# Neighbourhood attention: bias rows read by DMA instead of built on chip, a rearranged stage head, a third buffer of probabilities

**Profile.** How to read it: one execution, slowest core, us unless ns; L and a number is a source line. 1 busy time by engine, 2 the same in 40 slices (tenths; PEclk the granted TensorE clock), 3 DMA queues, 4 the chain that set the end, 5 groups by cost and what they waited for, 6 DMA issues and landing times. The chain is left out here.

```text
span 3959.9 us, 48043 instructions
## 1 busy us (share of the span) xinstructions
PE 3876.0 (98%) x18138; PEld 2409.1 (61%) x18138; DVE 1831.3 (46%) x3905; ACT 973.5 (25%) x1837; POOL 935.2 (24%) x992
## 2 busy tenths in 40 slices
PE   8999999999999999999999999999999999999998
PEld 4688997786558568567544565656544444444447
DVE  3227884676243366556476222222556442313134
ACT  4224332333124311155225211111122000000000
POOL 0005774001111111134132112113132122222223
PEclk9999999999999999999999999999999999999999
DMA  5420003111211122141131112123243211111113
GB/s 196 152 90 11 8 9 68 42 48 54 85 67 39 51 67 65 59 150 40 48 109 55 53 41 67 45 71 106 81 146 127 75 33 47 48 43 43 43 48 101
DMA packets 113715, 270.22 MB, mean 68 GB/s; under 512 B 15623, under 2 KB 45177, under 8 KB 112398
## 3 DMA queue, kind: packets, MB, share of 16 engines
q1 hardware_dynamic: 106512, 251.81, 19.3%
q0 software_dynamic: 5920, 13.25, 1.4%
q10 hardware_dynamic: 1056, 2.10, 0.2%
HBM read 218.53 MB, written 50.87 MB: 68 GB/s over the span
## 5 line engine op out<-in xcount | busy, mean ns | idle before, releaser
L452 PE MATMUL upper_banks<-sbuf 128*128 128x512 f32 (+1 forms) x2016 | 771.4, 545 | 1.5 <-issue 1.1
L3358 PE MATMUL upper_banks<-sbuf 128*128 128x512 f32 x1400 | 617.1, 596 | 5.0 <-ACT sbuf L3635 3.5
L452 PEld LDWEIGHTS upper_banks<-sbuf 128*128 128x128 f32 x2016 | 382.4, 190 | 388.7 <-issue 374.7
L3358 PEld LDWEIGHTS upper_banks<-sbuf 128*128 128x128 f32 x1400 | 263.3, 191 | 317.9 <-issue 308.2
L2502 PE MATMUL gla_prod<-sbuf 128*128 128x512 f32 x560 | 247.6, 593 | 0.3 <-DVE sbuf L2534 0.3
L608 DVE TENSOR_TENSOR sbuf<-upper_banks,sbuf 128x512 f32<-128x512 f32 (+1 forms) x140 | 81.9, 585 | 283.2 <-PE upper_banks L452 282.6
L404 POOL TENSOR_TENSOR sbuf<-sbuf 128x512 f32<-128x512 f32 x36 | 47.4, 1316 | 655.0 <-DMA sbuf<-in_w_mlp_out 306.9
L1039 PE MATMUL mla_banks<-sbuf 128*128 128x128 f32 x1344 | 175.9, 278 | 5.6 <-POOL sbuf L878 4.4
L2502 PEld LDWEIGHTS gla_prod<-sbuf 128*128 128x128 f32 x560 | 103.6, 190 | 119.9 <-issue 117.4
L1662 PE MATMUL mls_banks<-sbuf 128*128 128x512 f32 x392 | 175.1, 593 | 0.3 <-DVE sbuf L2079 0.3
L1039 PEld LDWEIGHTS mla_banks<-sbuf 128*128 128x128 f32 x1344 | 162.9, 192 | 10.5 <-POOL sbuf L878 7.3
(11 more groups left out here) (564 smaller groups left out, 6599.1 us busy)
## 6 DMA issues: line engine op xcount, KB each, us to landing
sbuf<-in_l_w_in SPq DMA_DIRECT2D x59, 512.0 KB, 4.0
sbuf<-in_w_in SPq DMA_DIRECT2D x52, 512.0 KB, 4.5
sbuf<-in_w_mlp_out SPq DMA_DIRECT2D x40, 512.0 KB, 3.6
sbuf<-in_w_mlp_in SPq DMA_DIRECT2D x32, 512.0 KB, 3.7
sbuf<-in_l_w_mod SPq DMA_DIRECT2D x24, 512.0 KB, 6.2
scratch_gates<-sbuf SPq DMA_DIRECT2D x48, 256.0 KB, 2.0
sbuf<-in_l_w_mod SPq DMA_DIRECT2D x8, 1024.0 KB, 16.6
sbuf<-in_l_w_out SPq DMA_DIRECT2D x16, 512.0 KB, 3.7
```

Source lines behind the costliest of these rows:

```text
L452: last = nc.tensor.matmul(bank_of(n, c)[:, 0:wd], lw[:, k * P:(k + 1) * P], right_operand(c, base, tw, k, o, wd, to), start=k == 0 and c i ...
L3358: last = nc.tensor.matmul(pb, lw[:, k * P:(k + 1) * P], rhs, start=k == 0 and c in ("P1", "P2", "P5"), stop=k == 3, skip_group_check=True)
```

**Timings so far.**

| what | before |
|---|---|
| median of 3 runs | 3959.82 us (3958.52 to 3967.68) |
| the profiled execution | 3962.81 us, span 3959.9 us |
| TensorE / VectorE / ScalarE / GpSimd busy | 98% / 46% / 25% / 24% |
| mean granted TensorE clock | 0.991 |
| last matmul of GLA starts | 1674.41 us |
| first matmul of the output projection (L4605) starts | 1897.3 us |
| one 512 KB load by the SyncE queue, issue to landing (page, part 6) | 3.6 to 4.5 us for most weights |

**Task.**

```python
# 16 x 64 grid of latent tokens, 8 heads of 64; each token sees 8 rows x 16 columns around it and 256 context keys
s_loc = einsum('bhcd,bhicjd->bhcij', qr, kw) * 64**-0.5 + rpb[h, row distance, column distance]
s_ctx = einsum('bhcd,bhnd->bhcn', qr, k_ctx) * 64**-0.5
p = softmax(concat([s_loc, s_ctx]))
na = einsum(p_loc, v_window) + einsum(p_ctx, v_ctx)
g = head_rmsnorm(gla_out, gla_norm)          # GLA's output is normalised by head
y = concat([g, na]) * silu(z) @ w_out
```

**Patch.**

- The layout of the inputs now holds the bias rows of every query column ready (in_na_bias); bias tiles of a slot are filled by four loads of 128 KB each on the SyncE queue instead of the table and GpSimd's copies. The scale of the scores moves into the eviction of the queries in GLA.
- The queries and keys of the first pair of heads are loaded while GLA still runs (first_in), into a place that GLA leaves free.
- The head loses the table and the four filling products. The first scores come first, gla_sums between the first slots; silu of seven of the eight gate tiles and the square root move into slots 1 and 4.
- A third buffer of probabilities; weigh of slot i-1 now stands ahead of the remaining turns of slot i, and the small products that spread GLA's norm (gates) leave weigh and follow those turns.

```diff
+        first_keys = s.sb("first_keys", [P, NLAT + T])          # in gla_layer
...
+                if n == first_z:
+                    for e in range(NE):
+                        sp.wait_ge(stored[e], 16 * sum(1 for m, i in ev_of.items() if m < n and i % NE == e))
+                    sp.dma_start(first_keys[:, 0:NLAT], nq_dram[0:P, :]).then_inc(first_in, 16)
+                    sp.dma_start(first_keys[:, NLAT:], nk_dram[0:P, :]).then_inc(first_in, 16)
...
-        pr = early[:, 0:3584].rearrange("p (i h t) -> p i h t", i=2, h=2)
+        pr = [early[:, 1792 * i:1792 * i + 1792].rearrange("p (h t) -> p h t", h=2) for i in range(2)] + [U[:, 6:8, NCTX:NCTX + 896]]
...
+            def load_bias(dst, h, e, rr, landed):
+                s0, r0 = NA_FIRST[e]
+                a, d0 = na_rows(s0, r0 + rr)
+                o = NCTX + 64 * a
+                sp.dma_start(dst[64 * rr:64 * rr + 64, o:o + 512], io["na_bias"][:, (16 * h + d0) * 64:(16 * h + d0 + 8) * 64]).then_inc(landed, 16)
...
+            sp.dma_start(zn[:, 0, :], z_dram[4 * P:5 * P, NCTX:T]).then_inc(zn_first, 16)
+            sp.wait_ge(cleared, 1)
+            middle(0)
+            border(0)
+            load_values(0)
+            border(1)
+            sp.wait_ge(cleared, 2)
+            middle(1)
...
-            gla_sums(0)
-            gla_sums(1)
-            for x in range(4):
-                nc.tensor.matmul(banks[:, 5, :], ident[:], osum[:, x, 0:512], start=True, stop=True)
-            pe.wait_ge(hot_in, 64)
-            for b in range(8):
-                table_part(b)
             for i in range(-2, NS + 1):
                 if i + 2 < NS:
                     scores(i + 2)
+                if i == -2:
+                    gla_sums(0)
+                    gla_sums(1)
+                if i >= 1:
+                    weigh(i - 1)
                 if 0 <= i < NS:
                     turn(i, range(2, nb[i]))
-                if i == -2:
-                    gla_sums(2)
-                    gla_sums(3)
-                if i >= 1:
-                    weigh(i - 1)
+                    gates(i)
                 if 0 <= i + 1 < NS:
                     turn(i + 1, range(2))
+                if i in (-1, 0):
+                    gla_sums(3 + i)
...
-            for b in range(8):
-                table_evict(b)
-            for j in range(4):
-                act.wait_ge(zg_in[j], 16)
-                nc.scalar.activation(zg[j], zg[j], ACT.Silu).then_inc(zsil, 1)
-            act.wait_ge(zn_in, 64)
-            for j in range(4):
-                nc.scalar.activation(zn[:, j, :], zn[:, j, :], ACT.Silu)
-            act.wait_ge(osum1, 4)
-            nc.scalar.activation(gcol[:], banks[:, 7, 0:32], ACT.Sqrt, bias=eps, scale=1.0 / P).then_inc(grooted, 1)
+            act.wait_ge(zn_first, 16)
+            nc.scalar.activation(zn[:, 0, :], zn[:, 0, :], ACT.Silu).then_inc(zn_up, 1)
             soft(0)
             for i in range(NS):
                 copy(i)
                 if i + 1 < NS:
                     soft(i + 1)
+                if i == 1:
+                    act.wait_ge(zg_in, 64)
+                    for j in range(4):
+                        last = nc.scalar.activation(zg[j], zg[j], ACT.Silu)
+                    last.then_inc(zsil, 1)
+                if i == 4:
+                    act.wait_ge(zn_in, 48)
+                    for j in range(1, 4):
+                        last = nc.scalar.activation(zn[:, j, :], zn[:, j, :], ACT.Silu)
+                    last.then_inc(zn_up, 1)
+                    act.wait_ge(gcopied, 1)
+                    nc.scalar.activation(gcol[:], gcol[:], ACT.Sqrt, bias=eps, scale=1.0 / P).then_inc(grooted, 1)
...
-                if i >= 2:
-                    dve.wait_ge(trans, first_b[i - 1])
+                if i >= 3:
+                    dve.wait_ge(trans, first_b[i - 2])
```

More of the change, by code:

```diff
@@ L21 @@
 NEG = -1e30
-WORDS = 51200
+WORDS = 53200
 LAT_WEIGHTS = 6256
@@ L2310, with gla_layer @@
 EQ = 384 + QB * QB
-def gla_layer(nc, name, U, H, io, nq_dram, nk_dram, nv_dram, z_dram, h_dram, osum, mod1, gain, rcol, ident):
+NA_SCALE = 64 ** -0.5
+NA_KEYS = 10240
+def gla_layer(nc, name, U, H, io, nq_dram, nk_dram, nv_dram, z_dram, h_dram, osum, mod1, gain, rcol, ident, first_in):
     CH = l1_chunks()
@@ L2330, in gla_layer @@
     ev_of = {n: i for i, n in enumerate(to_dram)}
+    first_z = min(n for n in to_dram if CH[n][4] == "z")
     by_dve = [c[6] in ADDS for c in CH]
@@ L2347, in gla_layer @@
     with Stage(nc, name) as s:
+        next_keys = Memory.top + NA_KEYS
         q, k = s.sb("q", [P, 2, NLAT]), s.sb("k", [P, 2, T])
@@ L2353, in gla_layer @@
         bg = s.sb("bg", [P, 2, 2])
+        dl = s.sb("dl", [P, 4, TT])
+        kd = s.sb("kd", [P, 2, P])
+        s.go_to(next_keys)
+        first_keys = s.sb("first_keys", [P, NLAT + T])
         keep = s.sb("keep", [P, 2, 512])
@@ L2356, in gla_layer @@
         b = s.sb("b", [P, 4, T])
-        dl = s.sb("dl", [P, 4, TT])
         ar = s.sb("ar", [P, 2, 384 + QB * QB])
         ex = s.sb("ex", [P, 2, 640 + QB * QB])
-        kd, kdT = s.sb("kd", [P, 2, P]), s.sb("kdT", [P, 2, P])
+        kdT = s.sb("kdT", [P, 2, P])
         ks = s.sb("ks", [P, 2, QB, P])
@@ L2503, in chunk, with factor @@
             last.then_inc(chunked, 1)
+        def factor(n):
+            return NA_SCALE if CH[n][4] == "nq" else 1.0
         def evict(act, n):
@@ L2512, in evict @@
                     act.wait_ge(dve_out, n_dve[before[-1] + 1])
-                nc.scalar.activation(kept[KEEPS[CH[n][6]]], prod[:, place_of[n], :], ACT.Copy).then_inc(act_out, 1)
+                nc.scalar.activation(kept[KEEPS[CH[n][6]]], prod[:, place_of[n], :], ACT.Copy, scale=factor(n)).then_inc(act_out, 1)
                 return
@@ L2517, in evict @@
             dst, src = dest(n)
-            nc.scalar.activation(dst, src, ACT.Copy).then_inc(act_out, 1)
+            nc.scalar.activation(dst, src, ACT.Copy, scale=factor(n)).then_inc(act_out, 1)
         def add(dve, n):
@@ L2533, in add @@
                     other = other.rearrange("p (a c) -> p a c", c=P)
-            nc.vector.tensor_tensor(dst, src, other, ALU.add).then_inc(dve_out, 1)
+            if CH[n][4] == "nq":
+                nc.vector.scalar_tensor_tensor(out=dst, in0=src, scalar=NA_SCALE, in1=other, op0=ALU.mult, op1=ALU.add).then_inc(dve_out, 1)
+            else:
+                nc.vector.tensor_tensor(dst, src, other, ALU.add).then_inc(dve_out, 1)
         @block.sync
@@ L4223, in na_rows, with na_block @@
     return ws - s0, ws - r + 7
-def na_block(nc, name, U, H, io, nq_dram, nk_dram, nv_dram, z_dram, h_dram, osum, mod1, rcol, ones, ident, eps, banks, ahead, ahead_at, gf, gx):
+def na_block(nc, name, U, H, io, nq_dram, nk_dram, nv_dram, z_dram, h_dram, osum, mod1, rcol, ones, ident, eps, banks, ahead, ahead_at, gf, gx, first_in):
     NU = len(NA_UNITS)
@@ L4250, in na_block @@
         w_next = [Memory.whole[0:P, ahead_at + i * D:ahead_at + (i + 1) * D] for i in range(4)]
-        early = s.sb("early", [P, 10240])
+        early = s.sb("early", [P, NA_KEYS])
         kv = s.sb("kv", [P, 2, 3584])
@@ L4257, in na_block @@
         mx, nm, sums, inv = (s.sb(c, [P, 4]) for c in ("mx", "nm", "sums", "inv"))
-        pr = early[:, 0:3584].rearrange("p (i h t) -> p i h t", i=2, h=2)
+        pr = [early[:, 1792 * i:1792 * i + 1792].rearrange("p (h t) -> p h t", h=2) for i in range(2)] + [U[:, 6:8, NCTX:NCTX + 896]]
         prT = early[:, 3584:7168].rearrange("p (i t q) -> p i t q", i=2, q=P)
         edge = early[:, 7168:10240].rearrange("p (e h t) -> p e h t", e=2, h=2)
-        hot = [early[64 * r:64 * r + 33, 0:4096] for r in range(2)]
-        osq = early[:, 4096:6144].rearrange("p (a t) -> p a t", a=2)
-        table = U[:, :, NCTX:T].rearrange("p h (d k) -> p h d k", k=64)
+        osq = [early[:, 3584 + j * NLAT:3584 + (j + 1) * NLAT] for j in range(3)] + [U[:, 5, NCTX:T]]
         q, k = kv[:, :, 0:NLAT], kv[:, :, NLAT:NLAT + T]
         v = kv[:, :, NLAT + T:].rearrange("p i (j c) -> p i j c", c=P)
-        quarters = lambda a: a.rearrange("p (n t) -> p n t", t=256)
-        zg = [quarters(kv[:, 1, j * NLAT:(j + 1) * NLAT]) for j in range(3)] + [H[:, 0:4, 0:256]]
+        zg = [U[:, j, NCTX:T] for j in range(4)]
         w = [kv[:, j // 3, j % 3 * D:(j % 3 + 1) * D] for j in range(6)] + [early[:, 7168 + j * D:7168 + (j + 1) * D] for j in range(2)]
@@ L4282, in na_block @@
         S = [banks[:, 2 * h:2 * h + 2].rearrange("p b t -> p (b t)") for h in range(2)]
-        hot_in, gl_in, gf_in, zn_in, mem_in = (s.sem(c) for c in ("hot_in", "gl_in", "gf_in", "zn_in", "mem_in"))
-        zg_in = [s.sem(f"zg_in{j}") for j in range(4)]
-        kv_in = [s.sem(f"kv_in{i}") for i in range(2)]
+        gl_in, gf_in, zn_in, mem_in = (s.sem(c) for c in ("gl_in", "gf_in", "zn_in", "mem_in"))
+        zg_in, zn_first = s.sem("zg_in"), s.sem("zn_first")
```

(176 more changed lines are left out.)

4 lines of the change are left out of this document (1 added, 3 removed).

**Effect.** The kernel needs nearly the same time, 0.34% more.

| what | before | after |
|---|---|---|
| median | 3960.83 us (6 runs) | 3974.78 us (6 runs, 3972.98 to 3981.4) |
| ratio to before | | 1.0034, 95% interval 1.0024 to 1.0044 |
| span of the profiled execution | 3959.9 us | 3972.3 us |
| TensorE / VectorE / ScalarE / GpSimd busy | 98 / 46 / 25 / 24% | 97 / 46 / 25 / 22% |
| first exponential of the stage starts | 1711.15 us | 1684.61 us |

The kernel became 0.34% slower. The last three rows say where: the head won 26.5 us, the slots lost 35.4 (221.6 us from the first exponential to the projection instead of 186.15), the projection lost another 5.1 (113.5 us instead of 108.4). Together +14.0 us; what follows differs by less than 2 us.

A forecast was written before the change was run, and what follows sets the result against it. The prediction took TensorE to bound the stage from its first exponential on, the head to set its beginning. Head 26, silus and root -8, recovered waits +2, GLA stores -1: 19 us less, 3941 us, 8 times in 10 between 3929 and 3953.

The forecast's parts named there:

- the slots would go on running back to back: Stage from its first exponential to the output projection: TensorE bounds it, with slots following each other without gaps.
- The third buffer and the earlier value products should recover 2 to 3 us.: Slots: both should win back 2 to 3 us of TensorE's waits; the sum counts 2.
- the first exponential at 1684 to 1686, some 26 us earlier.: Head of the stage: first exponential at 1684 to 1686 us instead of 1711.15, a gain of some 26 us.
- Some 8 us return: Slots: seven silus and the root, with table loads, now stand between exponentials; some 8 us of the gain lost.
- Waiting for stores in GLA may cost a microsecond.: GLA, the stage before: waiting for stores may cost 1 us, counted in the sum.
- The rival that was named, late loads and a cold clock for about 3963 us.: First slots: some 9 MB of loads delay gate or bias tiles, low clock; about 3963 us, no chance of its own.
- The sum of 19 us less, 3941 us.: Whole kernel: 26 - 8 + 2 - 1 = 19 us less, 3941 us; faster by over 0.3% with chance 0.78.

**Why the prediction was wrong.**

**The main cause.** A slot is one pair of heads by 128 queries. The change moved VectorE's copies of a slot's transposed probabilities behind bias_max (bias and row maximum) of the slot two later and behind the outputs of the slot before, and TensorE's value products ahead of the last transposes. The copies free the two banks that the next transposes need, so scores, bias_max, outputs, copy, transposes and the next scores became one circle. Two slots took 13.71 us instead of 11.81, with about 11.2 us of work on TensorE in them. In the whole stage TensorE waited 39.7 us for these copies (0.4 us before). With both loops put back into the old order, and all the rest of the change kept, that wait was 0.7 us and the kernel took 3939.5 us instead of 3974.8. The prediction said that the slots would go on running back to back. It counted TensorE's new order as a gain without following the waits through VectorE, and it does not mention the move on VectorE at all. That is the step that failed.

**"The third buffer and the earlier value products should recover 2 to 3 us."** Wrong for the value products, not shown for the buffer. With both loops in the old order, two buffers took 3941.3 us and three 3939.5, which the runs cannot tell apart, and with two no wait of bias_max for a free buffer shows. Earlier value products cost some 55 us where VectorE has its old order (3995.5 us against 3939.5), and make no difference clear of noise where it has its new one (3974.8 against 3979.0 with TensorE's old order). VectorE's later copies in their turn cost 40 us where TensorE has its old order (3979.0 against 3939.5): each loop is only as good as its fit to the other. VectorE's copies moved ahead of the outputs alone, with TensorE's new order kept, took 3953.8 us: 21 us better than the change as made, still 14 us behind the old pair.

**The head: "the first exponential at 1684 to 1686, some 26 us earlier."** Right in time: 1684.61 us, 26.5 us earlier. Keys loaded during the stage before, no table and no filling products, one bias tile and one silu ahead of the first exponential give that. The path was right only in part. The estimate adds two loads, one bias_max, one silu and one table load; ScalarE also had four squares of GLA's output (3.90 us) and a second table load (1.28 us) ahead of the exponential, and was through with all of it at 1684.44 us, 0.16 us before bias_max released it. That these did not show was luck.

**"Some 8 us return" for silus and root among the exponentials, less some 2 recovered.** About half of that net figure: with the old orders, from the first exponential to the projection took 189.2 us against 186.15 us before, 3.1 us more. This holds everything else that changed in the slots as well; the silus were not measured by themselves.

**"Waiting for stores in GLA may cost a microsecond."** It does not show: GLA's last matmul started at 1674.18 us, against 1674.41 before. In the five other traces with the same GLA it started between 1672.80 and 1677.69, so a microsecond could not be told here.

**The rival that was named, late loads and a cold clock for about 3963 us.** Not what happened. The loads did fill the DMA engines at the start (a share of 1.04 in the first 27.4 us of the slots), but with the same loads and the old orders the kernel took 3939.5 us; in the changed kernel VectorE waited for a bias load once, 7.2 us at the very start, which the estimate of the first exponential already held. The granted clock of those 27.4 us was 0.80, against 0.91 with the old orders; the difference is worth some 3 us, an estimate, and comes with the reordering, as the loads are the same. The end came out on the side that this rival stood for, for another reason.

**The sum of 19 us less, 3941 us.** It comes near the change without its two reorderings, 3939.5 us (23 us less than the 3962.7 us of the kernel before in the same series of runs), and in part by luck. In its traced execution the head gave 27.0 us, the slots took back 3.1 and the output projection 3.4, and the unchanged code from the next stage on took 5.0 us less; the last two were not in the sum.

**What stays open.** Of the 14.0 us by which the next stage began later, 5.1 lie in the output projection, whose code was not changed. There the granted clock dipped, which it did not do in the trace of the kernel before; (1 - clock) x 8 us over the four windows below gives 5.1 us. With the old orders the projection had such a dip too (0.90 and 0.76 in two windows of 10 us) and took 3.4 us more than before, and the four other variants with the new head had dips as well, so the dip does not hang on the reordering alone. One execution of each kernel was traced, so it is open whether other executions of the kernel before have such dips. What sets them off was not tried.

**What to carry to other kernels.**

Where a loop is shared by several in-order engines, a move in one engine's loop is costed on the circle of waits through all of them: write down, per iteration, the longest closed path (here scores, bias_max, outputs, copies, transposes, scores) and compare it with the busiest engine's own work. A copy that frees a small ring of buffers belongs ahead of work that is longer and due later, but only if its data come in time: VectorE's early copies were the fastest order with early transposes (3939.5 us) and the slowest with late ones (3995.5 us). So the producer's order has to be chosen with it. And read the whole diff, above all for the engine that is not the bottleneck: the two reordered loops cost 35 us here, more than the 26.5 us that the new head gave.

**What the runs showed of the hardware that was not expected.**

The clock fell in the middle of a stretch in which TensorE was busy throughout. The windows of the changed kernel in the output projection (us, busy times with TensorE first, granted clock, DMA share, GB/s):

```profile
1938.00:1946.00 8.00, 8.00 (x39) 5.70 (x38) 0.75 (x1) 2.79 (x4) 3.72 (x3) 0.71 0.32 104
1946.00:1954.00 8.00, 8.00 (x17) 3.34 (x17) 2.80 (x4) 0.00 (x0) 0.00 (x0) 0.86 0.39 158
1994.00:2002.00 8.00, 7.82 (x28) 4.04 (x27) 4.90 (x11) 2.66 (x6) 0.00 (x0) 0.84 0.00 1
2002.00:2010.00 8.00, 8.00 (x25) 4.08 (x24) 1.70 (x3) 1.28 (x3) 0.00 (x0) 0.95 0.01 2
```

Means between 0.5 and 1 are a part of the window at the lower level, 1.2 GHz; the slowest matmul of the projection's line L4607 took 1201 ns here, the median 592, and the slowest in the kernel before 697. Ahead of the first dip TensorE had been busy from 1906.19 to 1938 us but for one wait of 0.84 us, at a clock of 1.00; the kernel before had a wait as long at the same place and kept 1.00. So in these two traces the clock of the projection cannot be told from its own idle time.
